# Eight experts taken in an order computed on chip, and an expert's sums added in the next expert's body

**Trace summary.** The page is one execution under the profiler, slowest core; times in us unless marked ns, Lnnn a source line. Parts: engine busy times, 40 slices in busy tenths (PEclk is TensorE's granted clock), DMA queues, the critical chain, the costliest instruction groups (busy, mean ns, idle before and its releaser), DMA issues.

```text
span 2236.3 us, 25879 instructions
## 1 busy us (share of the span) xinstructions
PE 1963.2 (88%) x10179; PEld 1271.2 (57%) x10180; DVE 813.4 (36%) x1236; ACT 630.1 (28%) x1000; POOL 17.8 (1%) x24
## 2 busy tenths in 40 slices
PE   5999999988999999899997887777777777998896
PEld 3757678876777778766896222222222224665684
DVE  3157753443222243666564000000000003654785
ACT  3225332323222133433343000000000003544573
POOL 0000000000000000000000000000000000000000
PEclk8999999998999999999996999999999999999898
DMA  7740003223455432230142999999999998776592
GB/s 304 262 169 20 1 1 113 89 71 141 151 188 189 151 143 95 97 94 1 57 170 80 403 405 410 405 409 405 409 405 409 406 409 325 255 252 208 222 375 101
DMA packets 173843, 492.04 MB, mean 220 GB/s; under 512 B 8706, under 2 KB 62376, under 8 KB 167592
## 3 DMA queue, kind: packets, MB, share of 16 engines
q1 hardware_dynamic: 171696, 488.14, 58.3%
q10 hardware_dynamic: 2040, 2.41, 0.3%
HBM read 489.48 MB, written 1.05 MB: 219 GB/s over the span
## 4 chain that ended last, share of the span: by engine, by line
PE 66%; DMA 26%; DVE 4%; ACT 2%; issue 2%; SPq 0%; DVEq 0%; ACTq 0%
DMA ring<-in_moe_w 24%; PE ps L991 7%; PE ps L885 5%; PE ps L1010 5%; PE ps L1040 4%; PE ps L865 4%; PE ps L869 4%; PE ps L868 4%; PE ps L775 3%; PE ps L813 2%; PE ps L815 2%; PE ps L814 2%; PE ps L754 2%; PE ps L763 2%; PE ps L751 2%
## 5 line engine op out<-in xcount | busy, mean ns | idle before, releaser
L1010 PE MATMUL ps<-ring,R_mem 128*64 128x512 f32 (+3 forms) x2048 | 355.2, 505 | 85.3 <-DMA ring<-in_moe_w 82.2
L1010 PEld LDWEIGHTS ps<-ring,R_mem 128*64 128x64 f32 (+1 forms) x2048 | 111.1, 130 | 313.6 <-DMA ring<-in_moe_w 171.0
L1883 DVE TENSOR_TENSOR e_parts<-ring,e_parts 128x2048 fp32r<-128x2048 f32 x84 | 192.0, 2291 | 90.6 <-ACT e_parts L1390 90.3
L1051 PE MATMUL ps<-ring 128*64 128x512 f32 (+1 forms) x896 | 178.1, 551 | 45.0 <-DMA ring<-in_moe_w 39.8
L1901 DVE TENSOR_TENSOR R_mem<-R_mem,ps 128x512 f32<-128x512 f32 (+2 forms) x28 | 16.4, 587 | 534.1 <-PE ps L1010 534.1
L1390 ACT ACTIVATE e_parts<-ring 128x2048 fp32r<-128x2048 f32 x84 | 160.6, 1916 | 135.1 <-PE ps L1010 54.0
L991 PE MATMUL ps<-e_parts,he_parts 128*128 128x512 f32 x672 | 166.9, 403 | 19.4 <-DVE e_parts L1883 19.4
L991 PEld LDWEIGHTS ps<-e_parts,he_parts 128*128 128x128 f32 x672 | 126.7, 192 | 55.2 <-DVE e_parts L1883 21.8
L865 PE MATMUL ps<-hT_hi,ffw_hi 128*128 128x512 f32 x352 | 140.4, 399 | 9.6 <-DMA ring<-in_dense_w 6.0
L1051 PEld LDWEIGHTS ps<-ring 128*64 128x64 f32 (+1 forms) x896 | 47.5, 129 | 168.3 <-issue 88.6
L868 PE MATMUL ps<-hT_lo,ffw_hi 128*128 128x512 f32 x352 | 139.1, 395 | 0.0
(11 more groups left out here) (271 smaller groups left out, 3005.9 us busy)
## 6 DMA issues: line engine op xcount, KB each, us to landing
ring<-in_moe_w SPq DMA_DIRECT2D x336, 1024.0 KB, 13.2
ring<-in_w_ada SPq DMA_DIRECT2D x48, 1024.0 KB, 7.1
ring<-in_dense_w SPq DMA_DIRECT2D x33, 1024.0 KB, 10.2
ring<-in_w_in SPq DMA_DIRECT2D x22, 1024.0 KB, 7.5
ring<-in_w_out SPq DMA_DIRECT2D x8, 1024.0 KB, 6.3
ring<-in_w_o_mla SPq DMA_DIRECT2D x8, 512.0 KB, 3.6
ring<-in_w_o_gqa SPq DMA_DIRECT2D x8, 512.0 KB, 4.7
ring<-in_w_in SPq DMA_DIRECT2D x4, 768.0 KB, 6.1
```

The lines of the kernel that those rows point to most:

```text
L1010: mm = pe.matmul(ps[v.width * c:v.width * c + v.width, v.up_t[m] + half, at:at + wide], hTe[:, k, v.at:v.at + v.width], w[:, kk * cols + c ...
L1051: mm = pe.matmul(ps[v.width * cc:v.width * cc + v.width, v.y_t_bank, 0:n], gT_t(i)[:, v.width * c:v.width * c + v.width], w[:, at + cc * n ...
L1883: dve.tensor_tensor(e_parts[:, j % 3, 1, :], ring[x_slot(j)][:, 0:2048], e_parts[:, j % 3, 0, :], ALU.subtract).then_inc(sem("x_lo"), 1)
```

**Timings so far.**

- median of 3 runs: 2237.65 us (2237.05 to 2239.38)
- profiled execution: its time, its span: 2238.1 us, 2236.3 us
- TensorE busy: 1963.2 us (88%)
- VectorE busy: 813.4 us (36%)
- ScalarE busy: 630.1 us (28%)
- granted TensorE clock, mean: 0.968 of full speed
- HBM traffic: 490 MB, mean 219 GB/s
- loads of expert weights: 336 of 1 MB
- chain that ended last, DMA of expert weights: 24% of the span

**Reference program.**

```python
def moe_swiglu(h, router, w1, w3, w2):
    logits = (h @ router).astype(jnp.float32)
    top_val, top_idx = lax.top_k(logits, TOP_K)            # 2 of 8
    top_w = jax.nn.softmax(top_val, axis=-1)
    combine = jnp.sum(jax.nn.one_hot(top_idx, N_EXPERTS, dtype=jnp.float32) * top_w[..., None],
                      axis=-2).astype(h.dtype)
    y = jnp.zeros_like(h)
    for e in range(N_EXPERTS):
        y = y + combine[..., e:e + 1] * swiglu(h, w1[e], w3[e], w2[e])
    return y
```

**Change tried.** After the routing, VectorE ranks experts 1 to 7 by count (the greatest first, ties by index; rank r from 0) and writes `order`: rank r goes to turn min(2r + 1, 14 - 2r), so that the greatest gets turn 1, the second turn 3, the third turn 5, the fourth turn 7, and the fifth, sixth and seventh turns 6, 4 and 2. Expert 0 stays at turn 0. Every engine loads the expert's index from `order` into a register ahead of its count, SyncE and GpSimd too. The four additions of an expert's sums move from the end of its own body into the next turn's: after the one-hot columns `C_oh` in a body without `p`, after the first weight slab's second part in a body with `p`. The first turn adds sums of a PSUM memset to zero, and the last expert's are added behind the loop.

```diff
             nc.regs_mov(at, 0)
             nc.br(f"{name}_experts", engines=only)
             with nc.body(f"{name}_experts", valid_engines=only):
-                e = nc.snap(at, min_val=0, max_val=NE - 1)
+                turn = nc.snap(at, min_val=0, max_val=NE - 1)
+                e = eng.value_load(order[0:1, bass.ds(turn, 1)], min_val=0, max_val=NE - 1)
                 count = eng.value_load(cnt[0:1, bass.ds(e, 1)], min_val=0, max_val=LAT)
                 for i, tiling in enumerate(TILINGS):
                     asks = nc.cur_bb
                     if i < len(TILINGS) - 1:
                         eng.br_lt(count, tiling[0] + 1, on_true=f"{name}_tiling_{i}", on_false=f"{name}_over_{i}")
                         nc.switch_bb(f"{name}_tiling_{i}", parent=asks)
-                    body(e, Tiling(*tiling))
+                    body(turn, e, Tiling(*tiling))
+                    eng.wait_ge(sem("order_ready"), 1)
                     nc.regs_alu(at, at, 1, op=ALU.add)
                     ends = nc.cur_bb
                     last = f"{name}_last_{i}" if i < len(TILINGS) - 1 else f"{name}_end"
...
             w1 = a["moe_w1"][0].rearrange("e (k p) n -> p (e k) n", p=P)
             w3 = a["moe_w3"][0].rearrange("e (k p) n -> p (e k) n", p=P)
             w2 = a["moe_w2"][0].rearrange("e (f p) n -> p (e f) n", p=P)
-            with sp.Fori(0, NE) as e:
-                for j, (s, m, q) in enumerate(XSLABS):
-                    sp.wait_ge(slab_used, e * NX + (n_slabs + j - RING + 1))
-                    if m == "w2":
-                        src = w2[:, bass.ds(e * FET + (XS_AT[s] // P + 2 * q), 2), :]
-                    else:
-                        nk = 2048 // XS[s]
-                        src = (w1 if m == "w1" else w3)[:, bass.ds(e * KD + nk * q, nk), XS_AT[s]:XS_AT[s] + XS[s]]
-                    dst = ring[x_slot(j)][:, 0:2048].rearrange("p (k n) -> p k n", k=src.shape[1])
-                    sp.dma_start(dst, src).then_inc(loaded[x_slot(j)], 16)
+            def expert_slab(turn, e, j):
+                s, m, q = XSLABS[j]
+                sp.wait_ge(slab_used, turn * NX + (n_slabs + j - RING + 1))
+                if m == "w2":
+                    src = w2[:, bass.ds(e * FET + (XS_AT[s] // P + 2 * q), 2), :]
+                else:
+                    nk = 2048 // XS[s]
+                    src = (w1 if m == "w1" else w3)[:, bass.ds(e * KD + nk * q, nk), XS_AT[s]:XS_AT[s] + XS[s]]
+                dst = ring[x_slot(j)][:, 0:2048].rearrange("p (k n) -> p k n", k=src.shape[1])
+                sp.dma_start(dst, src).then_inc(loaded[x_slot(j)], 16)
+            for j in range(NX):
+                expert_slab(0, 0, j)
+            sp.wait_ge(sem("order_ready"), 1)
+            with sp.Fori(1, NE) as turn:
+                e = sp.value_load(order[0:1, bass.ds(turn, 1)], min_val=0, max_val=NE - 1)
+                for j in range(NX):
+                    expert_slab(turn, e, j)
             for t in range(2):
                 sp.wait_ge(sem("out_ready"), t + 1)
...
             pool.wait_ge(sem("hAll_a"), KD // 2)
             pool.wait_ge(sem("hAll_v"), KD // 2)
             pool.wait_ge(sem("first_ready"), 1)
-            with pool.Fori(1, NE) as e:
+            pool.wait_ge(sem("order_ready"), 1)
+            with pool.Fori(1, NE) as turn:
+                e = pool.value_load(order[0:1, bass.ds(turn, 1)], min_val=0, max_val=NE - 1)
                 at = pool.value_load(first[0:1, bass.ds(e, 1)], min_val=0, max_val=2 * LAT)
-                pool.wait_ge(slab_used, e * NX + (n_slabs - NX + XLAST[LAST_S, "w3"] + 1))
+                pool.wait_ge(slab_used, turn * NX + (n_slabs - NX + XLAST[LAST_S, "w3"] + 1))
                 pool.tensor_copy(hTe[:, :, :], hAll[:, :, bass.ds(at, LAT)]).then_inc(sem("hTe_ready"), 1)
         CONSTS = 7
...
             pe.wait_ge(sem("hAll_a"), KD // 2)
             pe.wait_ge(sem("hAll_v"), KD // 2)
-            def expert(e, v):
+            def expert(e, which, v):
                 used = pe.snap(e * NX)
                 e4 = pe.snap(e * 4)
...
                                 if s:
                                     pe.wait_ge(sem("h_t"), e4 + s)
                                 else:
-                                    pe.wait_ge(sem("acc_added"), e4 + 1)
+                                    pe.wait_ge(sem("acc_added"), e4 + 5)
                             elif q == 0 and not v.p and s:
                                 pe.wait_ge(sem("silu_t" if m == "w1" else "h_t"), e4 + s)
                             n = cols // v.tiles
...
                 def down(s):
                     if s == 0:
-                        pe.wait_ge(sem("acc_added"), e4 + 1)
+                        pe.wait_ge(sem("acc_added"), e4 + 5)
                     if v.p:
                         pe.wait_ge(sem("gT_p_lo"), e7 + XBANKS[s + 1])
                     if v.tail:
...
             dve.wait_ge(sem("pos_psum"), 1)
             dve.tensor_copy(cnt[:, 0:NE], ps[:, 3, 2 * NE:3 * NE])
             dve.tensor_copy(cntf[:, :], ps[:, 3, 2 * NE:3 * NE])
+            dve.tensor_copy(order[:, 0:1], iota[:, 0:1])
             then(dve.tensor_copy(pos[:, :, :], ps[:, 3, 0:2 * NE].rearrange("p (t e) -> p t e", t=2)))
             for g in range((LAT // G)):
                 dve.tensor_scalar(pos_g[:, g, :, :], pos[:, :, :], float(-g * G), None, ALU.add)
...
             dve.memset(y_h[:, :], 0.0).then_inc(sem("y_h_zero"), 1)
-            def expert(e, v):
+            def add_sums(turn, added):
+                dve.wait_ge(sem("acc_added"), added)
+                for t in range(2):
+                    dve.wait_ge(sem("sc_psum"), turn * 2 + (t + 1))
+                    for half in range(2):
+                        part = acc[:, t, half * 512:half * 512 + 512]
+                        dve.tensor_tensor(part, part, ps[:, (4, 6)[t] + half, :], ALU.add).then_inc(sem("acc_added"), 1)
+            def expert(e, which, v):
                 used = dve.snap(e * NX)
                 e4 = dve.snap(e * 4)
...
                     width, at = (P, 0) if v.p and n == 0 else (v.width, v.at)
                     for t in range(2):
                         slots = {P: iota[:, 0:P], G: iota_g[:, :], H: iota_h[:, :]}[width]
-                        ins = dve.tensor_scalar(C_oh(n)[:, t, :], slots, pos_g[:, at // G, t, bass.ds(e, 1)],
-                                                wgt[:, t, bass.ds(e, 1)], ALU.is_equal, ALU.mult)
+                        ins = dve.tensor_scalar(C_oh(n)[:, t, :], slots, pos_g[:, at // G, t, bass.ds(which, 1)],
+                                                wgt[:, t, bass.ds(which, 1)], ALU.is_equal, ALU.mult)
                 ins.then_inc(sem("C_ready"), 1)
                 def slab_lo(j):
...
                     dve.wait_ge(sem("he_hi"), e + 1)
                     dve.tensor_tensor(he_parts[:, 1, :, :], hTe[:, :, 0:P], he_parts[:, 0, :, :], ALU.subtract)\
                        .then_inc(sem("he_lo"), 1)
+                if not v.p:
+                    add_sums(e, e4 + 1)
                 for j in range(NX):
+                    if v.p and j == 1:
+                        add_sums(e, e4 + 1)
                     for s in range(len(XS)):
                         if j == XLAST[s, "w3"] + 3:
                             if v.p:
...
                     for s in range(LAST_S):
                         if v.p and j == (XLAST[s, "w3"] if v.shared else XAT[s + 1, "w1", 1]) + 3:
                             turned_lo(s)
-                if v.fin_v:
-                    dve.wait_ge(slab_used, used + (n_slabs + NX))
+                dve.wait_ge(slab_used, used + (n_slabs + NX))
                 dve.sem_inc(sem("fin_v"), 4 - v.fin_v)
                 if v.p:
                     dve.tensor_copy(y_p[:, 512:1024], ps[:, v.y_p_bank + 1, :]).then_inc(sem("fin_v"), 1)
...
                     for cc in range(2, 4):
                         dve.tensor_copy(y_h[H * cc:H * cc + H, cc * 256:cc * 256 + 256], ps[H * cc:H * cc + H, v.y_t_bank, 0:256])\
                            .then_inc(sem("fin_v"), 1)
-                for t in range(2):
-                    dve.wait_ge(sem("sc_psum"), e * 2 + t + 1)
-                    for half in range(2):
-                        part = acc[:, t, half * 512:half * 512 + 512]
-                        dve.tensor_tensor(part, part, ps[:, (4, 6)[t] + half, :], ALU.add).then_inc(sem("acc_added"), 1)
-                dve.wait_ge(sem("acc_added"), e * 4 + 5)
+                if v.shared:
+                    dve.wait_ge(sem("CT_psum"), e + 1)
             dve.wait_ge(sem("ex_ready"), 1)
             then(dve.tensor_tensor(ex[:, :, :], ex[:, :, :], sel[:, :, 0:NE], ALU.mult))
             then(dve.tensor_reduce(den[:, :], ex[:, :, :], AX.X, ALU.add))
             then(dve.reciprocal(dinv[:, :], den[:, :]))
             then(dve.tensor_tensor(wgt[:, :, 0:NE], ex[:, :, :], bc(dinv[:, :].unsqueeze(2), [P, 2, NE]), ALU.mult))
+            others = slice(1, NE)
```

(26 more changed lines are left out.)

**Forecast.** Light experts were taken as bound by the weight stream, heavy ones by TensorE and its splits. 11.5 us from the order plus 6 from the additions minus 4 for loads and entries gave about 13.5 us: 2224 us, range 2216 to 2231.

**Outcome.** New time over old: 0.9944, so faster.

The changed kernel takes 2226.45 us in the median of 4 runs (2222.74 to 2228.25), the kernel before 2238.52 us beside it: a ratio of 0.9944, 95% interval 0.9927 to 0.9962. About 12 us are gained, 0.56%.

A forecast was written before the change was run, and what follows sets the result against it.

The forecast's parts named there:

- 11.5 us from the order: Whole kernel: with light experts behind heavy ones, TensorE's last spreading ends near 2207 us instead of 2218.6 us.
- The light experts behind heavy ones: Each finds six weight slabs loaded and needs about 98 us instead of 108: 20 us less for two.
- The full ring: The six-slot weight ring stands full when a heavy expert ends; a light expert behind it then streams only 36 slabs.
- Two starts 3 us sooner: At heavy experts' starts behind light ones, moving additions and their wait lets TensorE start about 3 us sooner, twice: 6 us.
- Loads and entries, 4 us: Second register load and entry into another body cost about 1 us at each of four exposed starts: 4 us back.
- The last light expert's open end, 6 us: Kernel end: the last light expert's last product and spreading lie open, costing about 6 us.
- The rest of the kernel kept as it was: Outside the counted terms: heavy lengths of 195.7 us and 133.8 us kept; ranking and PSUM memset fall in VectorE's slack.
- the 11 us between the two heavy experts: Expert 7's start took 11 us behind expert 6; behind a light expert it was to take 13.2 us from the last slab.

**Why the time was forecast rightly, and its parts were not.**

"Light" are the six experts of up to 64 tokens, whose products wait for the weight stream; "heavy" are expert 6 (up to 160 tokens) and expert 7 (up to 128), which are bound by TensorE. "Spreading" is TensorE's scattering of an expert's result over the tokens into PSUM, which VectorE then adds to `acc`.

**The main cause.** The gain of 12 us (2238.52 to 2226.45 us, ratio 0.9944) is what the moved additions bring by themselves, and the new order adds nothing that shows once they are moved. With the additions moved and the experts in their old order the kernel took 2224.46 us (ratio 0.9929), 15.1 us less than before; the whole change, on the same chip, 2226.45 us (0.9933), 2 us more, which is within the intervals. The new order alone took 2234.27 us (0.9973), 5.3 us less. What paid in the move was not the 2.5 us of additions but the place of VectorE's wait. With VectorE's wait for the spreading put back at the end of its own body, and the additions left in the next one, the kernel took 2237.69 us (0.9991); with the additions put back ahead of the weight parts, but behind the entry into the next body, 2228.14 us (0.9946); both were timed on another chip, where the kernel before took 2239.18 us. So by the medians the wait at the end of the body costs about 13 us. In the profiled executions 10.8 us of this stand at three places: 6.0 at expert 7's start, 0.5 at expert 6's, 4.3 behind the last spreading, where it costs 1.3 us more than in the kernel before, since the additions then come behind the way out of the loop. For the additions ahead of the weight parts the medians give about 4 us, but the intervals overlap (0.993 to 0.9963 against 0.9906 to 0.9952); the starts of the two heavy experts show 1.9 us.

**What the wait held back.** In the kernel before, VectorE had nothing left of expert 6 at 2064.9 us, waited for the spreading, ended the additions at 2075.2, and entered expert 7's body until 2080.75. Expert 7's first product came 10.9 us after the spreading. With the move the entry takes the same 5.6 us but runs beside the spreading, and the product comes 3.65 us after it: 7.3 us of the gain in one place. VectorE's first part is then ready 1.4 us before that product, so the 3.65 us are no longer VectorE's. The way out of the loop, idle for 3.15 us in the kernel before, goes the same way: there the time from the last spreading to the end fell from 17.7 to 14.6 us. A further 1.6 us are gained at expert 6's start. These three make 11.9 of the 16.0 us between the two profiled executions; the rest lies inside the experts' own work and ahead of it, 1.7 us of it in expert 6's spreading, which took 8.80 us with some of its matmuls at the lower clock and 7.10 us without. The Trainium skill, "Runtime: NRT & Kernel Launch", section "Instruction fetch mechanics", says that a taken branch to code outside the engine's instruction window stalls until it is fetched. The traces fit this in part. VectorE's entry took 4.4 to 5.6 us out of expert 6's body in every execution where it can be read, against 1.8 to 2.2 us from a light body into the light body again in the kernel before. But from a light body into expert 6's it took 2.3 us there, and in the kernel with the new order alone 2.9 us into expert 6's and 2.4 us between the light body and expert 7's, either way, as from light to light: not every change of body is slow, and why the one out of expert 6's is stays open. The second register load of the changed kernels did not lengthen the slow entry (5.58 us before, 5.56 us with it); from light to light the entry took 2.4 instead of 1.8 to 2.2 us.

**The sum.** The prediction said 11.5 us from the order, 6 from the additions, 4 back for loads and entries, 2224 us in all; 2226.45 us lies in its range of 2216 to 2231. Term by term:

- *The light experts behind heavy ones.* It said 98 us from the spreading to the last slab, each, against 108 behind a light one: 20 us saved. Measured: 99.3 us behind expert 6 (1534.67 to 1634.00) and 105.9 us behind expert 7 (1775.47 to 1881.32), 11 us saved. The full ring is real. The second was mis-sized: TensorE began 4.83 us late, and its first 72 matmuls took 11.80 us instead of 8.84, at a lower granted clock after the idle time: 0.76 from 1780 to 1793 us, 1.00 while those behind expert 6 ran.
- *Two starts 3 us sooner.* Expert 6 started 1.4 us sooner after the light expert ahead (11.24 to 9.81 us), expert 7, against the new order alone, 3.5 us sooner (10.85 to 7.36): 5 us where 6 were said, with the cost of loads and entries at these starts already in it.
- *Loads and entries, 4 us.* Behind expert 7 alone they cost 4.83 us, and 2.2 us at expert 6, where VectorE's first part was ready at 1335.15 and TensorE began at 1337.31: about 7 us. They are part of the two items above and are not to be taken off again.
- *The last light expert's open end, 6 us.* From its last slab (2205.57) to the end of its spreading (2210.28) it took 4.7 us.
- *The rest of the kernel kept as it was.* From the last spreading to the end it was 1.5 us shorter (17.7 to 16.2 us), which the sum left out.

The largest term fell short by 9 us. The 4 us for loads and entries covered part of that, and most of the rest was made up by the open end, the shorter way to the end and starts that came a little sooner than said after their entries. That the sum came within 2.5 us of the time is in part luck.

**The step that failed** is the attribution. The prediction took the 11 us between the two heavy experts as what such a start costs, put one of 13.2 us behind a light expert in its place, and gave the moved additions 3 us at each of two starts behind light experts. But of these 10.9 us, 7.3 were entry and additions behind a wait, which the move takes out in the old order too. So the 11.5 us that it gave the order (7.5 with the loads and entries taken off) do not come on top of the move. Alone the two halves gain 15.1 and 5.3 us, together 13.1 us on that chip, 7.3 less than their sum. The profiled executions show most of this overlap at two places: the move saves 7.3 us where the heavy experts stand together and 3.5 us where a light one stands between, and behind the last spreading 3.1 against 1.6 us; where the rest lies is not shown. Once the additions are moved, the profiled executions show what the order still does: it saves the last 3.65 us of that start and 12.1 us in the light experts (540.6 us for five of them, against 324.3 for three and 101.3 and 103.0 from first to last product for the two behind heavy ones), 15.8 us in all. It gives back 7.4 us for expert 7's start behind a light expert, 4.8 for the entry behind expert 7, 2.8 for the last expert's open spreading and 1.6 at the end, 16.6 us. The two profiled executions (2220.3 and 2226.5 us) differ by a further 5.4 us: 1.7 up to expert 0's last product, 2.4 in expert 6's products, 1.7 in its spreading (7.10 and 8.80 us), and small pieces that cancel in part. The medians differ by 2.0 us only. With both heavy experts first and the light ones behind them, so that only one light expert finds a full ring, the kernel took 2221.92 us (0.9919): not slower.

**What to carry to other kernels.**

Put an engine's wait for another's last result behind its entry into the next loop body, not ahead of it: register loads, branch and code then pass under the other engine's work. In these kernels an entry took VectorE 1.7 to 5.6 us, which the profile shows only as "issue". Before putting work into another order for the sake of a prefetch, take out the waits at the boundaries, and count what each new kind of boundary costs: two cures for one gap don't add up (15.1 and 5.3 us alone, 13.1 us together). Where a change has two parts, price each alone in the kernel without the other.

**What the runs showed of the hardware that was not expected.**

- The changed kernels' times spread over 3.6 to 7.0 us, and the kernel before's over 8.3 us in its 12 runs on one chip. Part of it is the clock: the four runs of the changed kernel took 2228.25, 2227.85, 2225.05 and 2222.74 us at mean granted clocks of 0.966, 0.968, 0.969 and 0.973. From its first to its last product expert 6 took 186.6 us in the profiled execution of the changed kernel and 184.4 us in that of the kernel with both heavy experts first; the 24 us from 160 to 184 us behind its first product went at a granted clock of 0.79 in the one and 0.93 in the other.
- In expert 6's spreading in the kernel before, pairs of matmuls start 1.70 us apart at a granted clock of 0.50 (1.2 GHz, 2066.0 to 2069.4 us) and 0.86 us apart at 1.00 (2.4 GHz, 2070.3 to 2073.8 us). The whole spreading took 8.80 us in six of the eight profiled executions and 7.10 us in the other two. The Trainium skill, "TensorE: Matmul & The Clock Gate", section "What's actually happening", says that the number of slow matmuls at a kernel's start varies from run to run of one kernel. The mean clocks of the four runs above differ too; no run here counts the slow matmuls of one kernel from run to run.
